# Further blocks' expert weights requested and cast matrix by matrix, with more experts' weights cast ahead in DRAM

### What does this kernel compute?

```python
def expert_block(args):            # xblk: 128 rows, e: its expert
    xblk, e = args
    a = xblk @ w_gate[e]           # 1024 x 512
    b = xblk @ w_up[e]             # 1024 x 512
    return (jax.nn.silu(a) * b) @ w_down[e]   # 512 x 1024
...
x = x + rms_norm(y) routed through hier_moe   # top 1 of 4 groups, then top 2 of 8 experts
return rms_norm(x, final_norm_g)
```

### What was edited?

Each further block's weights are requested in three indirect loads, one for each matrix, with a semaphore each, from three tensors in DRAM in place of one. Gate and up of block i are requested in iteration i, once the parts of block i - 1 in the stage are cast; ScalarE and VectorE cast them between other steps of the iteration in place of its end. The experts cast ahead in DRAM are the even ones without 0 (15), so the casting loads in the expert part are those of 17. At the seam GpSimd clears `xb` and `xo`, which VectorE did, and `stage` is not cleared. Eight of the tiles of `x1` are loaded a little earlier in the last iteration. Some small tiles change their place in SBUF.

```diff
-CAST_EVERY = 15
-PRE_EXPERTS = [n for n in range(NE) if n % 3 == 2]
-CAST_EXPERTS = [n for n in range(NE) if n % 3 != 2]
+CAST_EVERY = 12
+PRE_EXPERTS = [n for n in range(NE) if n % 2 == 0 and n]
+CAST_EXPERTS = [n for n in range(NE) if n % 2 or not n]
...
             if i == NE - 1:
-
+                e.wait_ge(s_cA, 3 * NOV - 1)
+                e.wait_ge(s_cV, 3 * NOV - 1)
+                for t in range(8):
+                    e.dma_start(out=x1[:, t, :], in_=x1d[t * 128:(t + 1) * 128, :]).then_inc(d_x1l, 16)
...
-        e.memset(stage, 0.0).then_inc(s_fz, 1)
+        e.memset(xb[:].rearrange("p n r d -> p (n r d)").bitcast(F32), 0.0).then_inc(s_fz, 1)
+        e.memset(xo[:].rearrange("p n d -> p (n d)").bitcast(F32), 0.0).then_inc(s_fz, 1)
...
-        def more_weights_in(o):
+        def more_weights_in(o, c):
 
             e.wait_ge(s_Td, Td.at(0, "W0"))
-            if o:
-                e.wait_ge(s_cA, 3 * o)
-                e.wait_ge(s_cV, 3 * o)
-            e.indirect_dma_start(out=stage, out_offset=None, in_=w_exp, in_offset=bass.IndirectOffsetOnAxis(ap=widx[:, o:o + 1], axis=0), bounds_check=NE * 128 - 1, oob_is_err=False).then_inc(d_st, 16)
+            if o and c != 1:
+                e.wait_ge(s_cA, 3 * (o - 1) + (2, 0, 3)[c])
+            if o and c != 0:
+                e.wait_ge(s_cV, 3 * (o - 1) + (0, 2, 3)[c])
+            e.indirect_dma_start(out=stage[:, 4096 * c:4096 * c + 4096], out_offset=None, in_=w_mat[c], in_offset=bass.IndirectOffsetOnAxis(ap=widx[:, o:o + 1], axis=0), bounds_check=last_row, oob_is_err=False).then_inc(d_st[c], 16)
...
         for i in range(NE):
             cast = i + NSLOT in CAST_EXPERTS
             if 1 <= i - 1 < NOV:
-                more_weights_in(i - 1)
+                more_weights_in(i - 1, 2)
             if 0 <= i - 3 < NOV:
                 more_results_out(i - 3)
             if i + 4 < NE:
                 rows_in(i + 4)
+            if 1 <= i < NOV:
+                more_weights_in(i, 0)
+                more_weights_in(i, 1)
             if cast:
...
+            if 0 <= o + 1 < NOV:
+                cast_part(o + 1, 0, 0, 2048)
             if i + 1 < NE:
                 rows_turned(i + 1)
             result(i, 0)
+            if 0 <= o + 1 < NOV:
+                cast_part(o + 1, 0, 2048, 4096)
             result(i, 2)
...
-            if 0 <= o + 1 < NOV:
-                cast_part(o + 1, 0, 0, 2048)
-                cast_part(o + 1, 0, 2048, 4096)
...
-        e.memset(xb[:], 0.0).then_inc(s_Td, 1)
-        e.memset(xo[:], 0.0).then_inc(s_Td, 1)
...
+            if 0 <= o + 1 < NOV:
+                cast_part(o + 1, 1, 0, 2048)
             result(i, 1)
+            if 0 <= o + 1 < NOV:
+                cast_part(o + 1, 1, 2048, 4096)
             result(i, 3)
...
-            if 0 <= o + 1 < NOV:
-                cast_part(o + 1, 1, 0, 2048)
-                cast_part(o + 1, 1, 2048, 4096)
```

More of the change, by code:

```diff
@@ L75 @@
               "SL", "P1", "D1", "I1", "P2", "D2", "I2"])
-Td = Counter(["XZ", "OZ", "TSF", "JS", "HS", "IS", "C1", "C2", "C3", "NB", "IB", "CP", "EP", "NV", "CN", "BP", "R1", "R2", "R3", "R3B",
+Td = Counter(["TSF", "JS", "HS", "IS", "C1", "C2", "C3", "NB", "IB", "CP", "EP", "NV", "CN", "BP", "R1", "R2", "R3", "R3B",
               "C4", "EI", "W0", "TOF", "JO", "HO", "IO"])
@@ L126 @@
 CAST_FROM = 24
-CAST_EVERY = 15
-PRE_EXPERTS = [n for n in range(NE) if n % 3 == 2]
-CAST_EXPERTS = [n for n in range(NE) if n % 3 != 2]
-LOADS = {n: n // NSLOT + 1 for n in range(NE)}
+CAST_EVERY = 12
+PRE_EXPERTS = [n for n in range(NE) if n % 2 == 0 and n]
+CAST_EXPERTS = [n for n in range(NE) if n % 2 or not n]
+LOADS = {n: sum(1 for m in range(n % NSLOT, n + 1, NSLOT) if (m in PRE_EXPERTS) == (n in PRE_EXPERTS)) for n in range(NE)}
 def expert_uses():
@@ L180, in build @@
     wr_r = din("wr_r", [128, 8, 36]).ap()
-    w_exp = din("w_exp", [NE * 128, 3 * 4096]).ap()
+    w_mat = [din("w_" + m, [NE * 128, 4096]).ap() for m in ("gate", "up", "down")]
     g3_h = din("g3", [D])
@@ L222, in build @@
     s_gb = sem("s_gb")
-    d_st, s_cA, s_cV = sem("d_st"), sem("s_cA"), sem("s_cV")
+    d_st, s_cA, s_cV = [sem("d_sg"), sem("d_su"), sem("d_sd")], sem("s_cA"), sem("s_cV")
     s_eP, s_eA, s_eV = sem("s_eP"), sem("s_eA"), sem("s_eV")
@@ L285, in build @@
     g1_s = sb(dense, "g1_s", [128, 8], F32)
-    caw_s = sb(dense, "caw_s", [128, 4, 3], F32)
-    gA_s = sb(dense, "gA_s", [128, 4], F32)
     dcw_s = sb(dense, "dcw_s", [128, 12, 4], F32)
-    gdn_s = sb(dense, "gdn_s", [128, 1], F32)
     g2c_s = sb(dense, "g2c_s", [128, 8], F32)
     g2bc = sb(dense, "g2bc", [128, D], F32)
-    eps_o = sb(dense, "eps_o", [128, 1], F32)
     ab_s = sb(dense, "ab_s", [128, 2, 4], F32)
@@ L378, in build @@
     m_p = sb(dense, "m_p", [128, 2, 32], F32)
+    eps_o = sb(dense, "eps_o", [128, 1], F32)
+    gdn_s = sb(dense, "gdn_s", [128, 1], F32)
+    gA_s = sb(dense, "gA_s", [128, 4], F32)
+    caw_s = sb(dense, "caw_s", [128, 4, 3], F32)
     m_d = sb(dense, "m_d", [128, 2], F32)
@@ L445, in casting_matrix @@
         s = m % NSLOT
-        e.dma_start(out=wslot[s][:, 4096 * c:4096 * c + 4096].rearrange("p (a c) -> p a c", a=2), in_=w_exp[m * 128:(m + 1) * 128, 4096 * c:4096 * c + 4096].rearrange("p (a c) -> p a c", a=2)).then_inc((d_wg, d_wu, d_wd)[c][s], 16)
+        e.dma_start(out=wslot[s][:, 4096 * c:4096 * c + 4096].rearrange("p (a c) -> p a c", a=2), in_=w_mat[c][m * 128:(m + 1) * 128, :].rearrange("p (a c) -> p a c", a=2)).then_inc((d_wg, d_wu, d_wd)[c][s], 16)
     def sp_program(e):
@@ L503, in sp_program @@
             if i == NE - 1:
+                e.wait_ge(s_cA, 3 * NOV - 1)
+                e.wait_ge(s_cV, 3 * NOV - 1)
+                for t in range(8):
+                    e.dma_start(out=x1[:, t, :], in_=x1d[t * 128:(t + 1) * 128, :]).then_inc(d_x1l, 16)
                 e.wait_ge(s_cA, 3 * NOV)
                 e.wait_ge(s_cV, 3 * NOV)
-                for t in range(12):
+                for t in range(8, 12):
                     e.dma_start(out=x1[:, t, :], in_=x1d[t * 128:(t + 1) * 128, :]).then_inc(d_x1l, 16)
@@ L540, in cast_weights @@
         m, c = PRE_EXPERTS[k // 3], k % 3
-        e.dma_start(out=Wb[m * 128:(m + 1) * 128, 4096 * c:4096 * c + 4096].rearrange("p (a c) -> p a c", a=2), in_=w_exp[m * 128:(m + 1) * 128, 4096 * c:4096 * c + 4096].rearrange("p (a c) -> p a c", a=2)).then_inc(d_pre[m], 16)
+        e.dma_start(out=Wb[m * 128:(m + 1) * 128, 4096 * c:4096 * c + 4096].rearrange("p (a c) -> p a c", a=2), in_=w_mat[c][m * 128:(m + 1) * 128, :].rearrange("p (a c) -> p a c", a=2)).then_inc(d_pre[m], 16)
     def pool_program(e):
@@ L687, in pool_program @@
         e.reg_mov(last_result, 2 * S - 1)
+        last_row = e.alloc_register("last_row")
+        e.reg_mov(last_row, NE * 128 - 1)
         def rows_in(n):
@@ L722, in more_results_out @@
             e.indirect_dma_start(out=Ys, out_offset=bass.IndirectOffsetOnAxis(ap=sidx[:, 64 + o:65 + o], axis=0), in_=Yx[:, o % 2, :], in_offset=None, bounds_check=last_result, oob_is_err=False).then_inc(d_yo[o % 2], 16)
-        e.wait_ge(s_Td, Td.at(0, "OZ"))
+        e.wait_ge(s_fz, 2)
         rows_in(0)
@@ L731, in pool_program @@
         rows_in(2)
-        e.wait_ge(s_fz, 1)
-        more_weights_in(0)
+        for c in range(3):
+            more_weights_in(0, c)
         rows_in(3)
@@ L1371, in cast_part @@
         def cast_part(o, c, lo, hi):
-            e.wait_ge(d_st, 16 * (o + 1))
+            e.wait_ge(d_st[c], 16 * (o + 1))
             e.copy(out=wov[:, 4096 * c + lo:4096 * c + hi], in_=stage[:, 4096 * c + lo:4096 * c + hi]).then_inc(s_cA, 1)
@@ L1418, in act_program @@
                 e.copy(out=Yx[:, o % 2, 0:512], in_=ps(4 + u % 4)).then_inc(s_eA, 1)
-            if 0 <= o + 1 < NOV:
-                cast_part(o + 1, 0, 0, 2048)
-                cast_part(o + 1, 0, 2048, 4096)
-        e.wait_ge(s_fz, 2)
+        e.wait_ge(s_fz, 3)
         for t in range(NT):
@@ L1816, in make_inputs @@
     wi = w_in[:, :3584].reshape(8, 128, 28, 128).transpose(1, 2, 0, 3)
[L1817 to L1820, removed]
     return {
@@ L1834, in make_inputs @@
         "wr_r": np.ascontiguousarray(np.concatenate([inp["router_group_w"][0], inp["router_expert_w"][0]], axis=1).reshape(8, 128, 36).transpose(1, 0, 2)),
-        "w_exp": w_exp.reshape(NE * 128, 3 * 4096),
+        "w_gate": np.ascontiguousarray(inp["w_gate"][0].reshape(NE, 8, 128, FF).transpose(0, 2, 1, 3).reshape(NE * 128, 4096)),
+        "w_up": np.ascontiguousarray(inp["w_up"][0].reshape(NE, 8, 128, FF).transpose(0, 2, 1, 3).reshape(NE * 128, 4096)),
+        "w_down": np.ascontiguousarray(inp["w_down"][0].reshape(NE, 4, 128, D).transpose(0, 2, 1, 3).reshape(NE * 128, 4096)),
         "g3": np.ascontiguousarray(inp["final_norm_g"]),
```

### What does the profiler show before the change?

The page is one execution under the profiler, slowest core; times in us unless marked ns, Lnnn a source line. Parts: engine busy times, 40 slices in busy tenths (PEclk is TensorE's granted clock), DMA queues, the critical chain, the costliest instruction groups (busy, mean ns, idle before and its releaser), DMA issues.

```text
span 1779.1 us, 30598 instructions; the slowest of 8 cores (1742.1 to 1779.1 us)
## 1 busy us (share of the span) xinstructions
PE 1162.1 (65%) x10383; PEld 765.1 (43%) x10383; DVE 773.8 (43%) x1518; ACT 769.2 (43%) x1256; POOL 464.4 (26%) x599
## 2 busy tenths in 40 slices
PE   0677683865848748486562819668677777787835
PEld 0544361643625426254241606445445455454512
DVE  0545463654726537356346304334334333333418
ACT  0536263452544525445331415435435434444717
POOL 4121202112021021211204505334334334343200
PEclk9977785977958769588655959888898898898969
DMA  9622332414415225233703387687696696696388
GB/s 189 106 49 48 80 88 60 111 34 97 97 48 108 57 72 108 60 84 75 145 20 118 79 192 142 161 196 128 155 206 125 164 201 128 157 205 125 77 275 297
DMA packets 58614, 216.50 MB, mean 122 GB/s; under 512 B 19856, under 2 KB 20304, under 8 KB 41312
## 3 DMA queue, kind: packets, MB, share of 16 engines
q0 software_dynamic: 34960, 127.01, 39.8%
q1 hardware_dynamic: 23504, 87.53, 14.4%
HBM read 495.72 MB, written 73.16 MB: 320 GB/s over the span
## 4 chain that ended last, share of the span: by engine, by line
PE 33%; DMA 22%; issue 15%; DVE 14%; ACT 13%; POOL 2%; DVEq 1%; SPq 0%; ACTq 0%; POOLq 0%
DMA xw<-w_exp,widx 18%; PE psum L806 7%; PE psum L959 4%; PE psum L1058 4%; PE psum L1040 3%; DVE hT L1485 3%; ACT xw L1374 2%; PE psum L1022 2%; PE psum L1029 2%; DMA ab_s<-dtb 2%; DMA w<-Ys_scr 1%; DVE St L1583 1%; PE psum L1076 1%; DVE xw L1747 1%; DVE acc L1466 1%
## 5 line engine op out<-in xcount | busy, mean ns | idle before, releaser
L1374 ACT CAST xw<-xw 128x2048 bf16<-128x2048 f32 x90 | 167.8, 1897 | 190.7 <-DMA xw<-w_exp,widx 190.7
L1058 PE MATMUL psum<-xw,xoT 128*128 128x512 bf16 x480 | 142.9, 465 | 158.1 <-ACT xw L1374 158.1
L806 PE MATMUL psum<-hT,win 128*128 128x256 bf16 x1792 | 245.4, 298 | 0.0
L806 PEld LDWEIGHTS psum<-hT,win 128*128 128x128 bf16 x1792 | 182.5, 106 | 36.9
L1747 DVE CAST xw<-xw 128x2048 bf16<-128x2048 f32 x90 | 107.4, 1221 | 172.3 <-DMA xw<-w_exp,widx 172.3
L1058 PEld LDWEIGHTS psum<-xw,xoT 128*128 128x128 bf16 x480 | 53.7, 115 | 237.7 <-issue 207.9
L1040 PE MATMUL psum<-w,hmid 128*96 128x512 bf16 x512 | 117.9, 384 | 7.8 <-DVE hmid L1754 6.3
L1466 DVE SCALAR_TENSOR_TENSOR acc<-raw,dcw_s,acc 128x256 f32<-128x256 f32 x288 | 117.6, 477 | 3.0 <-ACT acc L1228 2.8
L710 POOL DMA_INDIRECT xw<-w_exp,widx x30 | 30.2, 1008 | 326.2 <-DVE xw L1747 232.6
L1029 PE MATMUL psum<-xbT,w 128*128 128x192 bf16 x1024 | 91.0, 248 | 2.5 <-DMA w<-w_exp 2.5
L1022 PE MATMUL psum<-xbT,w 128*128 128x192 bf16 x1024 | 91.4, 249 | 1.1 <-DVE xbT L1743 0.9
(11 more groups left out here) (324 smaller groups left out, 2258.6 us busy)
## 6 DMA issues: line engine op xcount, KB each, us to landing
w<-w_exp POOLq DMA_DIRECT2D x66, 1024.0 KB, 18.4
Wb_scr<-w_exp POOLq DMA_DIRECT2D x30, 1024.0 KB, 8.3
w<-Wb_scr SPq DMA_DIRECT2D x30, 1024.0 KB, 13.3
acc<-x_blk SPq DMA_DIRECT2D x8, 1024.0 KB, 5.1
xt<-x_tok SPq DMA_DIRECT2D x16, 512.0 KB, 6.1
x_scr<-xt SPq DMA_DIRECT2D x16, 512.0 KB, 5.1
xw<-x_scr SPq DMA_DIRECT2D x16, 512.0 KB, 13.7
w<-Ys_scr SPq DMA_DIRECT2D x32, 256.0 KB, 8.3
```

Source lines behind the costliest of these rows:

```text
L806: mm = e.matmul(ps(bk, TB, TB * j), lhsT=win[:, i0 + j, kc, :], rhs=hT[:, kc, :], start=(kc == 0), stop=(kc == 7))
L1058: mm = e.matmul(ps(bk), lhsT=xoT[:, kc, :], rhs=w[:, kc, :], start=(kc == 0), stop=(kc == 7))
L1374: e.copy(out=wov[:, 4096 * c + lo:4096 * c + hi], in_=stage[:, 4096 * c + lo:4096 * c + hi]).then_inc(s_cA, 1)
```

### How long did it take before?

| | |
|---|---|
| time, median of 3 runs | 1786.4 us (1783.34 to 1792.11) |
| profiled execution, span of the slowest core | 1779.1 us |
| spans of the 8 cores | 1742.1 to 1779.1 us |
| TensorE matmul busy | 1162.1 us, 65% |
| VectorE busy | 773.8 us, 43% |
| ScalarE busy | 769.2 us, 43% |
| GpSimd busy | 464.4 us, 26% |
| chain that ended last: PE / DMA / issue | 33% / 22% / 15% |
| of it waits for `xw<-w_exp,widx` | 18% |

### What happened to the run time?

Change in run time: -2.8%.

The kernel took 1740.1 us (median of 5 runs) against 1786.4 us before; the ratio is 0.972, with a 95% interval from 0.968 to 0.976. It is faster, by 46 us; 130 us had been forecast, and the time lies outside the range of 1622 to 1712 us. One of the five runs, of 1776.0 us, had the cores of one die at a lower clock; it counts in the median and not in the ratio.

What follows compares the result with a forecast made beforehand. Waits for the further block's weights, not TensorE, were taken to bound the expert part. Gains of 129 us there, about 5 on the first wait and about 3 at seam and x1, less about 7: net 130, 1656 us, range 1622 to 1712.

Steps and rivals of the forecast that it cites:

- What bounds the loop: Expert part: bound by neither TensorE nor a computing engine; waits for the further block's weights take 6.2 us per iteration.
- DMA work per iteration: Expert part: DMA engines' work falls from 16.0 us per iteration to about 14 to 15, at most 2.1 less.
- The step that failed: Expert part: gate and up requested almost an iteration ahead, before casting loads; 18.3 us per iteration, gaining 30 x 4.3 = 129 us.
- Dense part, seam, end: Fifteen more matrices cast in the dense part cost about 7 us; seam clearing and earlier x1 loads give about 3.
- The first long wait: Expert part: the first wait for the further block's weights, 42.18 us, partly a real load, shrinks by perhaps 5.
- The rival that had been named: ScalarE and VectorE: casts ahead of turned rows and results let late loads hold TensorE every iteration; 1802 us; slower 0.04.
- The other half of that rival: Dense part: the fifteen extra casts delay its own transfers by some 15 us, counted in the 1802 us.

### Why was the prediction right in direction and wrong in size?

**Main cause of the measured outcome.** The gain of 46 us comes from the five more experts whose weights are cast ahead in DRAM. With them alone the kernel took 1741.1 us, against 1740.1 us with the whole change and 1786.4 us before. An expert that is cast inside the loop brings a burst of large loads which holds up the further block's weights; with ten experts cast ahead two such bursts came in a row (iterations of 16.4, about 19 and about 30 us), with fifteen they come one at a time, and what TensorE waited for those weights fell from 138 to 84 us. The rest of the change without the five experts, requests matrix by matrix, seam and end, brought it to 1772.1 us, beside 1790.5 us for the kernel before, and in the loop it brought nothing on top of the fifteen experts. It could not, because the requests for the further block's weights still stood in a burst of loads in every second iteration. With the same bytes and only the three casting loads of an expert issued one by one, the kernel took 1668.8 us; with only the plain loads issued later, 1677.4 us (0.937 and 0.942 of the kernel before beside them, against 0.972 for the change).

**What bounds the loop: right.** The forecast read the pace as set by waits for the further block's weights and not by TensorE. Cutting the casting loads of the loop to a sixteenth took the kernel to 1659.7 us, and the last 26 iterations to 17.7 us each.

**DMA work per iteration: near, with a wrong start.** Forecast were 14 to 15 us of 16 engines, from 16.0; measured were 15.1 (71.4% of 300 us over 14.1 iterations). But the kernel before had 17.4 us (0.77 of 68 us over three iterations): the forecast divided the loads of three iterations by 3.27. So the DMA work lay above TensorE's 16.4 us before and lies just under it now, and the saving was 2.3 us, near the 2.1 that it had as the most.

**The step that failed: that early gate and up requests clear the waits, for 18.3 us per iteration.** The forecast took TensorE's 16.4 us between down projections as the floor, added 2 us for imperfect overlap, and held that gate and up, requested almost an iteration ahead and before the casting loads, had cleared the waits. It did not price the third request, for down, and took the other two as ahead of the casting loads, which they are only in one of two iterations. The down request can only go out when the stage's down part has been cast, and that is 8 us after an expert's three casting loads were issued. So it waited for all of them, and for the three plain loads that SyncE added 4.7 us behind it. Its data was cast 22 us after it was issued, and ScalarE stood 10.2 us before it, with the activation behind it that frees TensorE's bank. The next gate request went out 7.2 us after it, behind the same casting loads, and landed 0.7 us after the down data was there, so that with the down wait gone ScalarE would have stood some 7 us before the gate weights (an estimate from the iteration before). In the pattern looked at TensorE was idle for 6.92 us, and its down projection behind that took 5.08 us in place of 3.62, at a granted clock of 0.74 in place of 0.98. Measured were 21.1 us per iteration, so 37 us gained in the loop and not 129. With the order changed, iterations took 18.7 us (casting loads one by one) and 18.8 us (plain loads later): the term's size was within reach of this kernel, but not in the order in which the change issues its loads.

**Why a sum of DMA work did not show it.** The engines were busy for 0.72 of the time, and the loop waited for them nonetheless. All loads of two iterations were issued within 14 us, took 30 us at a share of 0.92, and the next casting loads were only issued 12 us after the burst, since in GpSimd's order they come behind the next down request, which stood for 11.46 us until the held cast was done. Burst and chain added up, 30 + 11 = 41 us per two iterations. Delaying the plain loads, in another queue, ended those waits: of TensorE's 113 us of waiting for that activation 1.7 us were left. So loads of one queue hold up requests of the other. The Trainium skill says so in "DMA: Bandwidth & Descriptors", section "Queues, rings and completion order": each DMA engine goes round robin between the queues that have work for it, packet by packet. The runs agree in this: with three plain loads issued 4.7 us behind it, a down request behind three casting loads had its data cast 21.9 us after its issue, and 14.5 us with the plain loads sent 10.3 us ahead of the casting loads. What a small request loses behind loads of its own queue is most of the 14.5 us: a request for up in the seam, with no casting load ahead, landed after 2.1 us. And in the run in which the up and down casting loads were moved behind the down request, the gate request's data was cast 20.3 us after its issue, with two casting and three plain loads just before it, and the kernel was 43 us slower than that of the change.

**An attempt of mine that fell.** I held, after the first trace, that moving two of three casting loads behind the down request would give 1625 to 1665 us. It gave 1783.3 us, because these two, and the plain loads, then stood ahead of the gate request. It was wanted 11.3 us after its issue, and its data was cast after 20.3 us. An order has to be right for every request, not for the one that waits at present.

**Dense part, seam, end.** Fifteen more matrices in the dense part were to cost 7 us; the expert part's first down projection came 7.1 us later, and as late with the fifteen experts alone (998.2 us in both). For the seam and the end together 3 us were forecast: the end gave 8.6 us, because eight tiles no longer delayed the results' loads (15.09 us of waiting became 3.08), and the seam next to nothing, since clearing on GpSimd freed 6 us and the first rows' load then took 7.91 us in place of 2.63. What of that load's time is the plain load of expert 2 that was issued shortly before was not tried. The first long wait, 42.18 us, was to shrink by 5 us; it is 24.78 us now, 17.4 less. The iteration that holds it went from 59.4 to 40.9 us, of which the next one took back 7. So this term was mis-sized too, to the good. The last 26 iterations, which carry the forecast of 18.3 us, gained 31 us (21.9 to 20.7 each).

**The rival that had been named** was that the casts, which now stand ahead of the turned rows and results on ScalarE, hold TensorE back in every iteration when a load is late, for 1802 us. It did happen in this sense: a late load stops ScalarE before the step that TensorE needs, in every second iteration. It made the gain smaller and did not turn it around. The other half of that rival, 15 us more in the dense part, did not come (7.1 us).

**What stays open.** Why the loop with fifteen experts is 19 us shorter without the split requests than with them (636.6 against 655.3 us) was not isolated. The traces show where: without them two of the iterations that otherwise wait pass in 17.8 and 17.7 us, where the others take 21 to 29, and the third takes 35.8 us in place of 40.9. In the kernel's time nothing of it is seen (1741.1 against 1740.1 us), since the slowest cores of the two differ less.

### What carries over to other kernels?

List every small request in a loop that something waits for, with its lead (from the earliest moment it may go out to the moment its data is wanted) and with the large loads of all queues that are issued shortly before it or while it is under way; the smallest lead decides, and a request that is freed can push the burst onto another. A mean DMA share of 0.7 says nothing against a DMA wait: look at the share in windows of a few us. Where large loads have slack (here the slot is wanted two iterations later), issue them one at a time between the small requests, which here brought the ratio to the kernel before from 0.972 to 0.937, some 60 us, with no byte less.

### What did the runs show of the hardware that I had not expected?

Holding three plain loads in one queue until the down weights are cast brought the ratio to the kernel before from 0.972 to 0.942, nearly as much as reordering the other queue (0.937).

In the kernels with three requests per further block, some cores show many short gaps, of 0.6 us on average in the kernel after, in the midst of a chain of matmuls that waits for nothing which the profile shows. In the kernel after, core 5 has 41 of them before matmuls of the up projection, 25.5 us in all, while its slowest core has none worth listing; with the casting loads cut to a sixteenth, and the DMA share down to 0.41, the slowest core still had 43, 27.5 us in all. In the kernel before, no core has more than 6.0 us of them in one place, in 2 gaps. So they do not need busy DMA engines. What makes them was not tried, and they may be part of the 15 us by which the run with the cut casting loads stayed above its expectation.
